# Streaming encoder step on one core: K and index-K products, first dense chunks and last output chunk reordered

**Profile.** One profiled execution on the slowest core, in us unless ns is written; L12 is line 12 of the kernel. 1 busy time (PEld: TensorE's weight loads), 2 busy tenths in 40 slices (PEclk: granted clock), 3 DMA queues, 4 the chain that ended last, 5 costly groups with the idle time before them and its releaser, 6 DMA issues.

```text
span 1526.3 us, 24618 instructions
## 1 busy us (share of the span) xinstructions
PE 1414.5 (93%) x9375; PEld 1253.1 (82%) x9375; DVE 1024.2 (67%) x1417; ACT 783.3 (51%) x1059; POOL 40.3 (3%) x66
## 2 busy tenths in 40 slices
PE   5899999998889999998999999987999999999984
PEld 4788998875889999997999988766788888888863
DVE  1476998775454444425879886644588988889855
ACT  1534447634433333225444675243477887878752
POOL 0000100000000000000001000000200000000100
PEclk8899999999989999999999999998699999999996
DMA  9856743124446877435767651246389999999952
GB/s 288 216 178 200 236 141 121 60 83 152 141 132 200 247 228 240 163 89 146 228 195 254 209 151 53 96 134 227 116 309 384 384 383 388 378 386 385 383 208 67
DMA packets 280084, 327.33 MB, mean 214 GB/s; under 512 B 32304, under 2 KB 190456, under 8 KB 279992
## 3 DMA queue, kind: packets, MB, share of 16 engines
q1 hardware_dynamic: 273042, 314.29, 62.0%
q10 hardware_dynamic: 5478, 6.53, 1.2%
q0 software_dynamic: 1472, 5.24, 1.0%
HBM read 310.84 MB, written 15.17 MB: 214 GB/s over the span
## 4 chain that ended last, share of the span: by engine, by line
PE 88%; DVE 5%; ACT 2%; DMA 2%; issue 2%; ACTq 1%; SPq 0%; POOLq 0%; DVEq 0%; POOL 0%
PE mmp L804 14%; PE mmp L806 13%; PE mmp L805 13%; PE mmp L1202 8%; PE mmp L1204 8%; PE mmp L1203 8%; PE mmp L798 7%; PE px L854 2%; PE py L774 2%; PE py L870 2%; PE px L774 1%; PE lg L969 1%; PE lg L774 1%; PE px L1011 1%; DVE hT L1772 1%
## 5 line engine op out<-in xcount | busy, mean ns | idle before, releaser
L804 PE MATMUL mmp<-hT_hi,wm_hi 128*128 128x320 f32 (+1 forms) x976 | 308.4, 316 | 11.1 <-issue 5.8
L806 PE MATMUL mmp<-hT_hi,ring_lo 128*128 128x320 f32 (+1 forms) x976 | 306.1, 314 | 0.0
L805 PE MATMUL mmp<-hT_lo,wm_hi 128*128 128x320 f32 (+1 forms) x848 | 263.9, 311 | 0.0
L1803 DVE TENSOR_TENSOR ring_lo<-ring,wm_hi 128x1024 fp32r<-128x1024 f32 (+1 forms) x124 | 148.2, 1201 | 93.1 <-ACT wm_hi L1408 90.7
L804 PEld LDWEIGHTS mmp<-hT_hi,wm_hi 128*128 128x128 f32 (+1 forms) x976 | 184.8, 189 | 16.5 <-issue 8.9
L806 PEld LDWEIGHTS mmp<-hT_hi,ring_lo 128*128 128x128 f32 (+1 forms) x976 | 184.6, 189 | 0.2
L1408 ACT CAST wm_hi<-ring 128x1024 fp32r<-128x1024 f32 (+1 forms) x124 | 126.6, 1028 | 96.9 <-PE mmp L806 78.4
L805 PEld LDWEIGHTS mmp<-hT_lo,wm_hi 128*128 128x128 f32 (+1 forms) x848 | 160.1, 189 | 0.1
L1363 ACT ACTIVATE tmp<-mmp 128x320 f32<-128x320 f32 x70 | 30.6, 438 | 233.8 <-PE mmp L806 164.7
L1891 DVE SCALAR_TENSOR_TENSOR conv<-u_conf,dwc,conv 128x350 f32<-128x350 f32 x240 | 132.2, 582 | 3.1
L804 PE MATMUL mmp<-h_hi,wd_hi 128*128 128x320 f32 x352 | 111.3, 316 | 8.8 <-DVE h_lo L2050 8.8
(11 more groups left out here) (364 smaller groups left out, 2893.8 us busy)
## 6 DMA issues: line engine op xcount, KB each, us to landing
ring<-in_w_in_dram SPq DMA_DIRECT2D x104, 512.0 KB, 4.5
ring<-in_w_exp_in_dram SPq DMA_DIRECT2D x64, 512.0 KB, 8.1
more<-in_w_exp_in_dram SPq DMA_DIRECT2D x64, 512.0 KB, 11.3
ring<-in_w_ada_dram SPq DMA_DIRECT2D x56, 512.0 KB, 6.9
more<-in_w_exp_out_dram SPq DMA_DIRECT2D x48, 512.0 KB, 5.5
ring<-in_w_ffn_in_dram SPq DMA_DIRECT2D x44, 512.0 KB, 5.9
wide<-in_w_ada_dram SPq DMA_DIRECT2D x40, 512.0 KB, 7.5
ring<-in_w_branch_dram SPq DMA_DIRECT2D x48, 256.0 KB, 2.8
```

The costliest lines, as they stand in the source:

```text
L804: nc.tensor.matmul(out, w_hi, x_hi, start=is_first, stop=False)
L805: nc.tensor.matmul(out, w_hi, x_lo, start=False, stop=False)
L806: return nc.tensor.matmul(out, w_lo, x_hi, start=False, stop=is_last)
L1803: V.tensor_tensor(mix_rows(ring_lo, l, s, r), mix_rows(ring, l, s, r), mix_hi(l, s, r).bitcast(F32), ALU.subtract).then_inc(mix_lo_ready, 1)
```

**Old kernel.**

| what | value |
|---|---|
| median of three runs | 1528.15 us (1525.77 to 1528.89) |
| the profiled execution: its own time, its span | 1528.08 us, 1526.3 us |
| mean granted TensorE clock | 0.958 |
| PE busy | 1414.5 us, 93% of the span |
| DVE busy, ACT busy | 1024.2 us (67%), 783.3 us (51%) |
| chain that ended last, by engine | PE 88%, DVE 5%, ACT 2%, DMA 2%, issue 2% |
| ACT CAST wd_hi (L1568), DVE wd_lo (L2024), mean of one | 1853 ns, 2230 ns |
| granted clock from 57 to 61 us (layer 0, first "glu 0" products) | 0.50 |
| granted clock from 705 to 709 us (the same products in layer 1) | 1.00 |
| granted clock from 418 to 426, 426 to 431, 436 to 441 us (dense layer, start) | 0.50, 0.50, 1.00 |

**Reference program.**

```python
for l in range(DEPTH):
    h = _rmsnorm(x, p["g_norm_mix"][l]) * (1 + scale_m) + shift_m
    # h @ w_in gives q, k, v, iq, ik, iw, glu, sc, gates; then three mixers
    # (sparse attention, conformer convolution, short convolution)
    merged = g_a * (attn @ w_branch[0]) + g_b * (conf @ w_branch[1]) + g_c * (short @ w_branch[2])
    x = x + gate_m * (merged @ w_out)
    h = _rmsnorm(x, p["g_norm_ffn"][l]) * (1 + scale_f) + shift_f
    f = _swiglu(h, w_ffn_in, w_ffn_out)      # layer 0
    f = _moe_swiglu(h, ...)                  # layer 1
    x = x + gate_f * f
y = _rmsnorm(x, p["g_final"])
```

**Modification.** For the K and index-K products the two chunks are taken together: for each block of hT one matmul for K and one for index-K. In the dense layer the first two chunks are taken together in the same way, block by block of h; h_hi is now made by ACT right behind each block of hT, and DVE makes h_lo in the loop that also scales the blocks. The last of the four output chunks is added to xT by DVE straight from PSUM, without the copy to tmp on ACT; it no longer takes a turn in the tmp buffers.

```diff
@@ -146,7 +146,7 @@
                 chunk(stage, l, j)
         for stage in ("glu", "cxs", "short", "attn", "conf", "out"):
             tmp[stage, l] = t
-            t += 4
+            t += 4 if stage != "out" else 3
         if l % 2 == 0:
             tmp["ffn_in", l] = t
             t += FC
@@ -379,6 +379,7 @@
         hi_ready = sem("hi_ready")
         lo_ready = sem("lo_ready")
         hl_ready = sem("hl_ready")
+        hh_ready = sem("hh_ready")
         mix_hi_ready = sem("mix_hi_ready")
         mix_lo_ready = sem("mix_lo_ready")
         hT_hi_ready = sem("hT_hi_ready")
@@ -940,8 +941,17 @@
                 if l:
                     pe.wait_ge(x_ready, DC // 2 * 2 * l + 3)
                     norm_sums(2 * l)
-                pair_chunk("qkv", l, 0, h_rhs, blocks=((0, P),), width=P, each=h_each(2 * l))
-                pair_chunk("qkv", l, 1, h_rhs, blocks=((0, P),), width=P)
+                for j in range(2):
+                    w_wait(ring_no["qkv", l, j])
+                    pair_wait(pair_no["qkv", l, j])
+                for i in range(DC):
+                    pe.wait_ge(h_ready, DC * 2 * l + i + 1)
+                    for j in range(2):
+                        ins = nc.tensor.matmul(mmp[:, 2 * (pair_no["qkv", l, j] % 2), 0:T],
+                                               slot_view(ring_no["qkv", l, j] % SLOTS, DC, P)[:, i, :], hT[:, i, :],
+                                               start=(i == 0), stop=(i == DC - 1))
+                        if i == DC - 1:
+                            ins.then_inc(chunk_done, 1)
                 ada_pair(l, ADA_AT_QKV[l][1])
 
                 def kv_transposes():
@@ -1105,7 +1115,21 @@
                         return [w[:, k % 2, 0:rows * width].rearrange("p (k n) -> p k n", k=rows)
                                 for w in (wd_hi, wd_lo)]
 
-                    for k in range(NFFN):
+                    firsts = [split_weights(k, DC, 2 * P) for k in range(2)]
+                    for k in range(2):
+                        pair_wait(pair_no["ffn", l, k])
+                    for i in range(DC):
+                        pe.wait_ge(hl_ready, i + 1)
+                        for k in range(2):
+                            hi, lo = firsts[k]
+                            for b in range(2):
+                                c = slice(b * P, (b + 1) * P)
+                                ins = three(mmp[:, 2 * (pair_no["ffn", l, k] % 2) + b, 0:T], hi[:, i, c], lo[:, i, c],
+                                            h_hi[:, i, :], h_lo[:, i, :], i == 0, i == DC - 1)
+                            if i == DC - 1:
+                                ins.then_inc(chunk_done, 1)
+                    ada_pair(*ADA_AT_FFN[1])
+                    for k in range(2, NFFN):
                         if k < FC:
                             hi, lo = split_weights(k, DC, 2 * P)
                             pair_wait(pair_no["ffn", l, k])
@@ -1113,8 +1137,6 @@
                                 out = mmp[:, 2 * (pair_no["ffn", l, k] % 2) + b, 0:T]
                                 c = slice(b * P, (b + 1) * P)
                                 for i in range(DC):
-                                    if k == 0 and b == 0:
-                                        pe.wait_ge(hl_ready, i + 1)
                                     ins = three(out, hi[:, i, c], lo[:, i, c], h_hi[:, i, :], h_lo[:, i, :], i == 0,
                                                 i == DC - 1)
                         else:
@@ -1583,7 +1605,8 @@
 
                             high(0)
                             high(1)
-                        to_tmp(stage, l, j, ACT.Copy, ACT.Copy, tmp_before[stage, l] + j)
+                        if stage == "conf" or j < 3:
+                            to_tmp(stage, l, j, ACT.Copy, ACT.Copy, tmp_before[stage, l] + j)
                         if stage == "out" and j < 2:
                             mix_high(NPROJ + 2 + j, 1)
                         if stage == "conf" and j >= 1:
@@ -1595,7 +1618,14 @@
                             merged_high(3)
 
                 if l % 2 == 0:
-                    norm(2 * l + 1, gain_of(1), shift_of(1), pairs=(3,))
+                    square(2 * l + 1, 3)
+                    norm_std(2 * l + 1)
+                    for c in range(DC):
+                        act.wait_ge(xn_ready, DC * (2 * l + 1) + c + 1)
+                        nc.scalar.activation(hT[:, c, 0:TP], hT[:, c, 0:TP], ACT.Identity, scale=gain_of(1)(c),
+                                             bias=shift_of(1)(c)).then_inc(h_ready, 1)
+                        act.wait_ge(h_ready, DC * (2 * l + 1) + c + 1)
+                        copy(h_hi[:, c, :], hT[:, c, :]).then_inc(hh_ready, 1)
                     for k in range(NFFN):
                         if k < FC:
                             to_tmp("ffn", l, k, ACT.Silu, ACT.Copy, tmp_before["ffn_in", l] + k, split=True)
@@ -2036,19 +2066,37 @@
                         low(0)
                         low(1)
                     t = tmp_before["out", l] + j
-                    dve.wait_ge(tmp_ready, t + 1)
-                    add_to_x(2 * j, tmp[:, t % 2, 0, :], 0)
-                    add_to_x(2 * j + 1, tmp[:, t % 2, 1, :], 0).then_inc(tmp_free, 1)
-                    dve.wait_ge(tmp_free, t + 1)
-                    dve.sem_inc(x_ready, 1)
+                    if j < 3:
+                        dve.wait_ge(tmp_ready, t + 1)
+                        add_to_x(2 * j, tmp[:, t % 2, 0, :], 0)
+                        add_to_x(2 * j + 1, tmp[:, t % 2, 1, :], 0).then_inc(tmp_free, 1)
+                        dve.wait_ge(tmp_free, t + 1)
+                        dve.sem_inc(x_ready, 1)
+                q = pair_no["out", l, 3]
+                dve.wait_ge(pair_evac, q)
+                dve.wait_ge(chunk_done, ring_no["out", l, 3] + 1)
+                for b in range(2):
+                    ins = add_to_x(6 + b, mmp[:, 2 * (q % 2) + b, 0:T], 0)
+                link(ins)
+                dve.sem_inc(x_ready, 1)
+                dve.sem_inc(pair_evac, 1)
+                dve.sem_inc(slot_free[ring_no["out", l, 3] % SLOTS], 1)
 
                 if l % 2 == 0:
-                    norm(2 * l + 1)
-                    for c in range(DC):
-                        dve.wait_ge(h_ready, DC * (2 * l + 1) + c + 1)
-                        link(V.tensor_copy(h_hi[:, c, :], hT[:, c, :]))
-                        V.tensor_tensor(h_lo[:, c, :], hT[:, c, :], h_hi[:, c, :].bitcast(F32),
-                                        ALU.subtract).then_inc(hl_ready, 1)
+                    norm_stats(2 * l + 1)
+                    n1 = DC * (2 * l + 1)
+                    for c in range(DC + 2):
+                        if c < DC:
+                            V.tensor_tensor(hT[:, c, :], xT[:, c, :], rstd[:], ALU.mult).then_inc(xn_step, 1)
+                        if 0 < c <= DC:
+                            dve.wait_ge(xn_step, n1 + c)
+                            cols = hT[:, c - 1, TP:T]
+                            V.tensor_scalar(cols, cols, gain[:, l, 1, c - 1, 1:2], mods[:, l, 23 + c, 1:2],
+                                            ALU.mult, ALU.add).then_inc(xn_ready, 1)
+                        if c > 1:
+                            dve.wait_ge(hh_ready, c - 1)
+                            V.tensor_tensor(h_lo[:, c - 2, :], hT[:, c - 2, :], h_hi[:, c - 2, :].bitcast(F32),
+                                            ALU.subtract).then_inc(hl_ready, 1)
 
                     for k in range(NFFN):
                         if k < FC:
```

**Forecast.** PE was taken to bound the kernel (93% busy), so a wait there is paid in full. The terms 3.9 + 2.3 + 3.7 + 0.8 - 0.9 gave 9.8 us slower: 1538 us, range 1531.5 to 1543 us.

**Effect.** Run time went up by 0.74%.

The changed kernel takes 1540.02 us (median of 4 runs, 1538.79 to 1541.74) against 1528.46 us for the kernel before, measured beside it: a ratio of 1.0074, 95% interval 1.0056 to 1.0093, so 0.74% slower. The profiled execution took 1540.62 us, its span is 1538.8 us; that of the kernel before was 1526.3 us, 12.5 us shorter.

A forecast was written before the change was run, and what follows sets the result against it.

The forecast's parts named there:

- strongest way to be wrong: "glu 0" load lands much sooner, neither layer's wait grows, dense layer keeps 3.1 us: about 1524.5 us; faster chance 0.04.
- the side-by-side order wins nothing at the K products: K products: the 32 matmuls run 10.54 us with no later wait, and take the same time side by side.
- The sizes of the two waits: Ahead of "glu 0": load, CAST and PE move later, about 3.9 us in layer 1 and 3.7 us in layer 0.
- The clock behind layer 1's wait: Layer 1, behind the "glu 0" wait: a wait near 6 us should drop the clock, about 2.3 us more.
- The dense layer: Dense layer: first product 3.1 us sooner, but chunk 2's split starts late and the clock may drop; 0.8 us lost.
- The output chunk: Last out chunk: layer 1 saves the copy, about 0.9 us; layer 0 saves nothing, DVE being busy with wd_lo.
- The sum: Whole kernel: 3.9 + 2.3 + 3.7 + 0.8 - 0.9 = 9.8 us slower; chance of slower by over 0.2% 0.88.

**Why the prediction was right.**

The forecast was 1538 us, 9.8 us slower; measured were 1540.02 us, 11.6 us slower.

**The main cause.** Weights stream through four ring slots, and the chunk behind the adaLN pair, "glu 0", reuses the slot of the K chunk. With K and index-K side by side, K's chunk ends with index-K's and not ahead of it, so the load of "glu 0" is issued later: in layer 1, 11.4 us behind the first K product instead of 6.3. PE's wait ahead of the first "glu 0" product grew from 1.78 to 5.89 us in layer 1 and from 3.06 to 6.23 us in layer 0. Shown: with the old order of the matmuls and only this slot given back late, the kernel took 1538.77 us against 1528.02, 10.75 us more; with the K products side by side and nothing else changed, 1538.39; with that part undone in the changed kernel 1530.82; and with both K weights in one slot, so that "glu 0" did not depend on them, the waits fell to 1.75 us and the kernel took 1531.83 us with the products still side by side. Of the change's 12.5 us in the two profiled executions these two waits are 7.3. The Trainium skill, page "DMA: Bandwidth & Descriptors", section "Rules for kernel authors", advises to issue a DMA early and to wait on its semaphore late. The traces agree: the load lands 5.5 to 6.8 us after its issue, early or late, and in layer 1, where the issue moved from 4.2 us ahead of the first adaLN product to 0.4 us ahead of it, PE's wait grew by 4.1 us. The prediction had named as its strongest way to be wrong that a later load would land much sooner; it landed 0.6 us sooner in layer 0 and 0.3 us later in layer 1.

**That the side-by-side order wins nothing at the K products** held. The only idle time that the profile shows for the 32 matmul instructions of the two chunks was ahead of the first, 4.76 us in layer 1 before and after. A block of hT came from ACT every 0.61 us. One product with a block, which the profile shows as two instructions 0.533 us apart, took 1.07 us at the lower clock that PE had there, so that PE was never short of blocks, in the old order either. By the time the clock rose (granted 0.99 from 695 to 696 us, steps of 0.267 us) ACT had made the last block, at 695.2 us.

**The sizes of the two waits** were predicted as 3.9 and 3.7 us; PE's waits grew by 4.1 and 3.2 us. In layer 0 the issue came 3.8 us later against the adaLN products, but the load landed 0.6 us sooner. The K matmuls of layer 1 also took 11.87 instead of 10.54 us, 1.3 us that the sum did not have. The order need not be the reason: with the old order put back in the changed kernel they took 11.89 us. In the traces of all eight kernels they took 10.30 to 11.89 us in the old order (five kernels) and 11.07 to 11.87 us side by side (three).

**The clock behind layer 1's wait** was predicted to fall and to cost 2.3 us. It fell: 0.50 from 716 to 719 us, where it had been 1.00 from 705 to 709. About 13 matmuls went at steps of 0.267 instead of 0.147 us, 1.6 us; the term was mis-sized. Further on, the trace can't show it: from the first "glu 0" product to the last sums of the second norm the changed kernel took 0.6 us less than the one before, of which the output chunk explains 0.8, and with the K products side by side and nothing else changed this stretch took 348.61 us, as before. Near 1000 us both kernels run at the lower clock for a while, and the kernel before the longer: its granted clock was 0.77, 0.89 and 1.00 in the three windows of 10 us from 990 us on, against 1.00, 0.98 and 0.85 after. That is 3.4 us of lost clock against 1.7, which makes up for the 1.6.

**The dense layer** was predicted as 3.1 us won, about as much lost again, 0.8 us slower in sum. With h_hi made by ACT, the first product came 3.1 us sooner behind the norm (wait 5.70 instead of 8.79 us). With the first two chunks taken together, both buffers of split weights came free together, and chunk 2 waited 2.78 us for its CAST (1.91) and subtraction (2.29). Behind that the clock was 0.50 from 449.9 to 453.1 us, 12 matmuls or 1.5 us, where 2.3 were predicted. The stretch came out 1.1 us longer, and this part alone gave a ratio of 1.0011 (1.0003 to 1.0020), about 1.7 us of 1528. So here a part that only moved a wait, and added a stretch at the lower clock behind its new place, netted a small loss.

**The output chunk** was predicted to save 0.9 us in layer 1 and nothing in layer 0. Ahead of the last sums of layer 1 the wait fell by 0.82 us; in layer 0 it stayed at 2.7 us, since DVE was splitting weights until then. But the part alone gave 1.0008 (0.9999 to 1.0017), so the saving is not seen in the whole. That term holds on its stretch only.

**The sum** came to 9.8 us. The same five terms (layer 1's wait and the clock behind it, layer 0's wait, the dense layer, the output chunk), read from the two traces, are 4.1 + 1.6 + 3.2 + 1.1 - 0.8 = 9.2 us. The forecast is near the measured 11.6 us by its mechanism, but 2.4 us of the outcome are in none of its terms.

**What the sum left out** are the 1.3 us of the K matmuls and two stretches whose code is unchanged. In the two profiled executions the start, with its first loads, took 1.3 us longer (42.26 against 40.98 us to the first K product). The traces of the eight kernels have 40.90 to 42.87 us there, with the least where the K part was undone in the changed kernel, so this difference is within what the start varies by. Behind layer 1's second norm 2.4 us went, of which 1.7 us in the 48 gather products (13.29 us before, 15.03 after, with the granted clock at 0.50 from 1092 to 1108 us after). It is bound to no part of the change: these products took 13.33 us with only the slot given back late, 14.64 with the K products alone side by side, and 15.03 in the other four kernels, the one with only the output chunk changed and the one with only the dense layer changed among them. The trace of the kernel before has the second shortest end stretch of the eight (472.4 us, the others 472.1 to 475.6), though its whole is that of the median. Whether a change of the time at which the products start moves the clock there, or chance does, one trace of each can't tell.

**What to carry to other kernels.**

Before two chunks of a ring are interleaved, ask which later load takes the slot of the first one: interleaving makes both end at the end, and the earlier slot's next load slips by about the length of the second chunk (3.4 and 5.1 us here, the second with 1.3 us of slower matmuls in it). Interleave only where the consumer was starved between its first and last block; a wait ahead of the first block alone is not shortened by it (4.76 us here in either order). Where two chunks share two buffers, as the split weights of the dense layer do, interleaving them frees both buffers together, and the wait that was taken from the front comes back ahead of the third chunk (2.78 us here, of 3.1 won).

**What the runs showed of the hardware.**

Whether the clock fell did not go by the length of the wait alone. Behind a wait of 3.06 us ahead of layer 0's "glu 0" the kernel before had a granted clock of 0.50 from 57 to 61 us. With the K part undone in the changed kernel the wait was 2.92 us, and the clock stayed at 1.00. Yet behind the shorter wait of 2.78 us in the dense layer it fell to 0.50, about 1 us after the work had resumed (at 448.93 us). The window behind the wait of 2.92 us, and again the one behind 2.78 us:

```profile
57.00:61.00 4.00, 4.00 (x28) 4.00 (x28) 4.00 (x7) 2.00 (x2) 0.00 (x0) 1.00 1.15 208
```

```profile
449.90:453.10 3.20, 3.20 (x14) 3.20 (x13) 2.69 (x2) 0.00 (x0) 0.00 (x0) 0.50 1.12 300
```

The same 32 K matmuls of layer 1, behind the same 4.76 us of idle time, took 10.30 to 11.89 us in the traces of the eight kernels, and the 48 gather products 13.29 to 15.03 us. Stretches read from one trace thus carry an uncertainty of 1 to 2 us from the clock alone. The granted clock showed only the levels 0.50 and 1.00 where a window lay wholly in one of them, which agrees with the Trainium skill, page "TensorE: Matmul & The Clock Gate", section "What's actually happening", where the gate passes either half of the pulses or all.

The add to xT from PSUM took the same time as from SBUF, 1.26 to 1.27 us for the four instructions.
